# Delta-rule scan: turned inverses of levels 2 to 5 by products with exchanged operands instead of transposes

## What was changed

At each level the kernel has the turned inverse `XT` and the masked product `W_`. Exchanging the operands of the second product gives its transpose, so the turned inverse of the next level is now made by a second set of products of 64x64 from the same two tiles, right behind the first set, and the transposes are left for level 1 alone. A product writes to the half of the partitions that its output column picks, so the turned inverse lies in another arrangement at odd levels than at even ones (`turned_at`), and `lower` and `inverse_at` follow it. ScalarE copies both parities out in one instruction of 128x1024 instead of two of 128x512.

```diff
--- before.py
+++ after.py
@@ -318,7 +318,8 @@
         ArbT = chunked("arb_t", 28)
         NT_ = chunked("n_t", 40)
         X = chunked("inv", 44)
-        XT = chunked("inv_t", 48)
+        XT_both = place("inv_t", [P, 16, CH], at=48 * KB)
+        XT = [XT_both[:, 8 * par:8 * par + 8, :] for par in range(2)]
         W_ = chunked("w_lev", 52)
         AakT = chunked("aak_t", 64)
         CY = chunked("cy", 68)
@@ -1014,6 +1015,12 @@
                     act.wait_ge(rw["xt_psum"], 10 * a + 2 * l + par + 1)
                     nc.scalar.activation(flat(XT[par]), PS[:, 4 + par, :], ACT.Copy).then_inc(rw["xt_out"], 1)
 
+                def both_turned_out(a, l):
+                    act.wait_ge(rw["xt_psum"], 10 * a + 2 * l + 2)
+                    nc.scalar.activation(XT_both[:, :, :].rearrange("p (q v m) s -> p q v (m s)", q=2, v=2),
+                                         PS[:, 4:6, :].rearrange("p v (q c) -> p q v c", q=2), ACT.Copy
+                                         ).then_inc(rw["xt_out"], 2)
+
                 def raw_out(a, i, dst):
                     act.wait_ge(rw["m_psum"], 5 * a + i)
                     for par in range(2):
@@ -1037,8 +1044,7 @@
                             raw_out(a, 3, ArbT)
                         if l == 2:
                             raw_out(a, 4, ArkT)
-                        for par in range(2):
-                            xt_out(a, l, par)
+                        both_turned_out(a, l)
                         if a:
                             if l == 1:
                                 square(0)
@@ -2010,9 +2016,21 @@
             def lower(par, l, a):
 
                 for n, hf, half, al in tiles():
-                    mm = nc.tensor.matmul(PS[al, 2 * par + hf, n // 2 * CH:(n // 2 + 1) * CH], NT_[par][half, n, :],
-                                          X[par][half, n, :], start=True, stop=True)
+                    o, _ = turned_at(l, n, hf)
+                    mm = nc.tensor.matmul(PS[o, 2 * par + hf, n // 2 * CH:(n // 2 + 1) * CH], NT_[par][half, n, :],
+                                          X[par][half, inverse_at(l, n, hf), :], start=True, stop=True)
                 mm.then_inc(rw["w_psum"], 1)
+
+            def inverse_at(l, n, hf):
+
+                return 2 * (n // 2) + (turned_at(l - 1, n, hf)[0].start // CH if l > 1 else n % 2)
+
+            def turned_at(l, n, hf):
+
+
+                m, q = n // 2, n % 2
+                here, there = (q, hf ^ q) if l % 2 else (hf ^ q, q)
+                return slice(CH * here, CH * here + CH), 2 * m + hf if l == 1 else 4 * there + m
 
             def turn_x(par):
 
@@ -2042,7 +2060,6 @@
                                 gate(2 * a + 1)
                         else:
                             lower(par, l, a)
-                            turn_x(par)
                     if l == 1:
                         pe.wait_ge(rw["g_out"], 2 * a + 2)
                         products(BT, RT, 6, 1)
@@ -2058,13 +2075,23 @@
                         pe.wait_ge(rw["w_out"], 10 * a + 2 * (l - 1) + par + 1)
                         pe.wait_ge(rw["xt_out"], 10 * a + 2 * (l - 1) + par + 1)
                         for n, hf, half, al in tiles():
-                            xt, w = XT[par][al, 2 * (n // 2) + hf, :], W_[par][al, 4 * hf + n // 2, :]
-                            dst = PS[half, 2 * par + n % 2, n // 2 * CH:(n // 2 + 1) * CH]
+                            o, i = turned_at(l, n, hf)
+                            xt, w = XT[par][o, i, :], W_[par][o, 4 * hf + n // 2, :]
+                            dst = PS[half, 2 * par + o.start // CH, n // 2 * CH:(n // 2 + 1) * CH]
                             if l < LEVELS - 1:
                                 mm = nc.tensor.matmul(dst, xt, w, start=True, stop=True)
                             else:
                                 mm = nc.tensor.matmul(dst, w, xt, start=True, stop=True)
                         mm.then_inc(rw["p_psum" if l < LEVELS - 1 else "xf_psum"], 1)
+                    if l < LEVELS - 1:
+                        for par in range(2):
+                            for n, hf, half, al in tiles():
+                                o, i = turned_at(l, n, hf)
+                                to, _ = turned_at(l + 1, n, hf)
+                                c = (4 * par + n // 2) * CH
+                                mm = nc.tensor.matmul(PS[to, 4 + o.start // CH, c:c + CH], W_[par][o, 4 * hf + n // 2, :],
+                                                      XT[par][o, i, :], start=True, stop=True)
+                            mm.then_inc(rw["xt_psum"], 1)
 
             def values(a):
```

## The program it belongs to

```python
def wkv7_scan(r, decay, k, v, a, b):
    def step(S, inp):
        r_t, w_t, k_t, v_t, a_t, b_t = inp
        sa = jnp.einsum('bhij,bhj->bhi', S, a_t)
        S = (S * w_t[:, :, None, :] + sa[..., None] * b_t[:, :, None, :]
             + v_t[..., None] * k_t[:, :, None, :])
        return S, jnp.einsum('bhij,bhj->bhi', S, r_t)
    ...

# in the first layer, with 16 heads of 64 and 256 tokens:
y = wkv7_scan(rh, decay, kh, vh, -kk, kk * ah)
```

## The kernel as it stood

| | before |
|---|---|
| median of 3 runs | 694.05 us (687.0 to 694.5) |
| profiled execution, its time | 693.41 us |
| its span | 691.7 us |
| mean granted TensorE clock | 0.977 |
| TensorE matmuls busy | 630.1 us (91%), 6047 instructions |
| VectorE busy | 363.7 us (53%) |
| ScalarE busy | 263.0 us (38%) |

### One profiled run, no edit

The page is one execution under the profiler, slowest core; times in us unless marked ns, Lnnn a source line. Parts: engine busy times, 40 slices in busy tenths (PEclk is TensorE's granted clock), DMA queues, the critical chain, the costliest instruction groups (busy, mean ns, idle before and its releaser), DMA issues. The chain is left out here.

```text
span 691.7 us, 13967 instructions
## 1 busy us (share of the span) xinstructions
PE 630.1 (91%) x6047; PEld 434.5 (63%) x6047; DVE 363.7 (53%) x585; ACT 263.0 (38%) x384; POOL 93.9 (14%) x128
## 2 busy tenths in 40 slices
PE   4799979999998879899999989999979989999994
PEld 4675858868867868544444359998757744444432
DVE  3893896743476495613322376577644641233326
ACT  5454552444153434222211345566643532121212
POOL 9830054021024030000000000012120000000000
PEclk9999999899999999999999999999999999999998
DMA  9960534200000118999999932543202999999911
GB/s 276 301 205 13 170 122 153 100 3 5 4 4 5 63 40 337 410 409 409 409 409 409 359 125 77 169 130 132 104 1 76 408 408 409 409 409 409 409 41 63
DMA packets 48643, 145.16 MB, mean 210 GB/s; under 512 B 4808, under 2 KB 4976, under 8 KB 48576
## 3 DMA queue, kind: packets, MB, share of 16 engines
q1 hardware_dynamic: 47696, 142.28, 54.6%
q0 software_dynamic: 880, 1.91, 1.2%
HBM read 143.11 MB, written 1.05 MB: 208 GB/s over the span
## 5 line engine op out<-in xcount | busy, mean ns | idle before, releaser
L1166 DVE TENSOR_TENSOR w_lo<-w_ring,w_hi 128x2048 fp32r<-128x2048 f32 x32 | 75.5, 2366 | 22.5 <-PE ps L1860 12.0
L707 ACT ACTIVATE w_hi<-w_ring 128x2048 fp32r<-128x2048 f32 x32 | 60.9, 1911 | 58.8 <-PE ps L1860 39.3
L1858 PE MATMUL ps<-w_hi,xa_hi 128*128 128x512 f32 x128 | 53.5, 418 | 15.0 <-DVE w_lo L1166 6.7
L1353 DVE SCALAR_TENSOR_TENSOR hact_s<-silu_s,slot_gates,ps 128x256 f32<-128x256 f32 x16 | 7.7, 480 | 105.5 <-issue 69.7
L1859 PE MATMUL ps<-w_lo,xa_hi 128*128 128x512 f32 x128 | 52.2, 407 | 0.0
L1860 PE MATMUL ps<-w_hi,xa_lo 128*128 128x512 f32 x128 | 52.1, 407 | 0.0
L678 POOL TENSOR_TENSOR att<-att,causal 128x256 f32<-128x256 f32 x16 | 14.9, 951 | 255.9 <-ACT att L1102 255.9
L2399 PE MATMUL ps<-load,xe 128*64 128x512 f32 x192 | 43.3, 596 | 4.2 <-ACT xe L812 2.6
L2412 PE MATMUL ps<-load,hs 128*64 128x512 f32 x192 | 43.3, 593 | 0.5 <-DVE y_lo L1359 0.5
L2399 PE MATMUL ps<-load,xT 128*64 128x512 f32 x192 | 43.1, 602 | 0.0
L821 ACT ACTIVATE silu_s<-ps,slot_gates 128x256 f32<-128x256 f32 x16 | 7.6, 472 | 93.4 <-issue 81.3
(11 more groups left out here) (369 smaller groups left out, 1406.5 us busy)
## 6 DMA issues: line engine op xcount, KB each, us to landing
load<-in_moe_w_gate_dram SPq DMA_DIRECT2D x48, 512.0 KB, 11.6
load<-in_moe_w_up_dram SPq DMA_DIRECT2D x48, 512.0 KB, 12.9
load<-in_moe_w_down_dram SPq DMA_DIRECT2D x48, 512.0 KB, 14.1
w_ring<-in_rw_w_rkv_dram SPq DMA_DIRECT2D x24, 512.0 KB, 7.2
w_ring<-in_moe_w_gate_dram SPq DMA_DIRECT2D x16, 512.0 KB, 12.2
w_ring<-in_moe_w_up_dram SPq DMA_DIRECT2D x16, 512.0 KB, 13.3
w_ring<-in_moe_w_down_dram SPq DMA_DIRECT2D x16, 512.0 KB, 12.0
w_ring<-in_w_kv_dram SPq DMA_DIRECT2D x16, 512.0 KB, 5.0
```

Source lines behind the costliest of these rows:

```text
L707: nc.scalar.activation(whi[n % HI][:, :, :], w_ring[n % RING][:, :, :], ACT.Copy).then_inc(hi_ready, 1)
L1166: nc.vector.tensor_tensor(wlo[n % LO][:, :, :], w_ring[n % RING][:, :, :], whi[n % HI][:, :, :].bitcast(f32), ALU.subtract).then_inc(lo_re ...
L1858: nc.tensor.matmul(dst, xh, wh, start=start, stop=False)
```

## Measured

Change in run time: +1.7%.

| | before | after |
|---|---|---|
| median | 694.27 us (4 runs, 687.0 to 695.4) | 705.35 us (4 runs, 701.95 to 707.12) |
| ratio, 95% interval | | 1.0168 (1.0134 to 1.0202) |
| span of the profiled execution | 691.7 us | 703.5 us |
| mean granted TensorE clock | 0.977 | 0.969 |
| TensorE matmuls busy | 630.1 us, x6047 | 630.6 us, x6495 |

A forecast was written before the change was run, and what follows sets the result against it. The prediction took TensorE's stream of small products to pace the scan's levels. Gains of 2 x 3 x 0.3 + 0.2 = 2.0 us, less 0.5 us for instruction supply, left 1.5 us: 692.5 us, between 687 and 696.

The forecast's parts named there:

- The exchange of work, one for one: Scan levels, per half of the heads: two transpose sets (1.16 us) go, 64 more products (about 1.1 us) come.
- The gain of 2.0 us by waits that go away: Scan levels: no 0.22 us wait for ScalarE's copy, fewer short pauses; about 0.3 us a level, 0.2 us at the last.
- The pauses booked at 0.5 us: TensorE's instruction supply in the scan: 512 products added, 64 transposes removed, 0.5 us booked as loss.
- the strongest way to a slower kernel: Scan: issue pauses grow with small products, 1.7 us per 256, so 3.4 us for 512; about 695 us; slower by over 1%: 3%.
- The second half of the heads: Last scan level there: VectorE's gated rows hold it up, TensorE already waits 1.11 us for masking, so nothing is gained.
- The range: Whole kernel time: between 687 and 696 us, since the times before differ by 7 us among themselves.

## Review

### Why the prediction was wrong

Predicted were 692.5 us with 88% for no change beyond 1%; measured were 705.35 us, 1.0168 times the kernel before. **The main cause is the supply of instructions to TensorE.** The instruction queue brings them in blocks of about 16 KB, 128 pairs of weight load and product, and in the levels of the scan a block arrives every 3.6 us or so. The change puts 64 short products where 8 long transposes were, which lifts a level from 200 to 256 pairs, from 1.56 to 2 blocks, and TensorE stands still until they are there: its pauses put down to "issue", in which it waited for nothing that the profile shows, grew from 5.0 to 19.8 us between 138 and 235 us. The whole change adds 448 pairs; 3.5 blocks at 3.6 us are 12.6 us, and by the ratio it cost 11.7 us.

- **The exchange of work, one for one: right.** The prediction priced the transposes of a level at 1.16 us and the new products at 1.1 us. TensorE's busy time went from 630.1 to 630.6 us. (From the start of one set of products to the start of the next, without a pause, it is 0.93 us.)
- **The gain of 2.0 us by waits that go away: right in kind, but worth nothing.** The 1.4 us of waits for ScalarE's copy did vanish. A wait that ends sooner gives nothing when the next instruction isn't there yet.
- **The pauses booked at 0.5 us: the step that failed.** The prediction took TensorE in the levels for an engine that is paced by its own work, and booked only 0.5 us for a slower supply of instructions. It saw 1.7 us of such pauses in the first half's levels (its rows have 0.4 us more, at the first products), and named their growth as the strongest way to a slower kernel, but scaled them by the number of products (1.7 us for 256 make 3.4 us for 512, 695 us). They don't scale so. They are what is left when the time to fetch the instructions exceeds the time to execute them. Before, the transposes kept TensorE busy with few instructions and hid most of the fetching; the change takes away that cover and adds instructions at once. The count to make was of blocks: 256 pairs a level are 2 blocks, 7.2 us, against 3.7 to 4.4 us of work for TensorE in such a level (four sets of 64 products at 0.93 to 1.1 us).
- **Shown by experiments.** In the kernel before, 64 added products a level whose results nobody reads cost 11.5 us (ratio 1.0166, 1.0114 to 1.0218), as much as the change. Eight added transposes a level at the same place, with the same 1.1 us on TensorE, cost 0.9 us (1.0013, 0.9984 to 1.0041). In the changed kernel these eight transposes cost nothing measurable (1.0159 against 1.0168 times the kernel before). What stays argued is the fetch itself: that it, and not something else at the border of a block, holds TensorE is read from the packets' spacing and number, and no run changes the fetch alone.
- **The second half of the heads.** The prediction gave the last level there nothing, since VectorE holds it up. In fact its levels lost 3.6 us against 7.4 in the first half. VectorE's gated rows may be why it lost less; no run here separates that.
- **The clock.** In the changed kernel's profile the granted clock falls to 0.66 and 0.50 of full speed (0.50 is the lower of its two levels, 1.2 GHz) in two 5 us stretches of the scan, just after pauses of about 1.9 and 2.0 us. It isn't the cause: with eight spare transposes a level added the changed kernel showed 1.00 in both stretches and took the same time, and the kernel before with 64 added products a level took the same 30.5 us for the first half's levels at 1.00. How much it cost in this one execution stays open: 60 products of level 4 took 3.45 us in the first fall and 2.41 us at 1.00 in the second half. The chunks behind the second half's levels, where the second fall lies, took 2.1 us longer.
- **The range.** It was drawn from the spread of the times before, 687 to 696 us, and from a sum whose largest risk was priced at 3.4 us at most, where the pauses grew by 14.8 us.

### What to carry to other kernels

Where TensorE runs long trains of very short matmuls, count instructions as well as time: compare the pairs of weight load and matmul in a stretch with the spacing of the instruction queue's packets in the trace. Idle time put down to "issue" at regular intervals, some of it already in the kernel before, says that this limit is touched; then one 128x128 transpose is worth more than eight 64x64 products of the same total time, and work with few instructions is close to free (here some 9 us of it cost 0.9 us, -1.1 to 2.8). Pauses of this kind are a remainder, and adding instructions doesn't raise them in proportion: it uncovers them.

### What was unexpected of the hardware

- Instruction blocks of about 16 KB came every 3.6 us in the kernel before and no faster in the changed one, though no other DMA traffic ran in that stretch (mean 5 and 4 GB/s, the instruction queue alone). In the changed kernel each began 0.6 to 1.9 us behind one of TensorE's starts.
- 256 pairs took 7.23 us from pause to pause, whether all were 64x64 products (the changed kernel) or some of them transposes (the kernel before with 64 spare products a level): the time went by the count of pairs, and the transposes' 1.16 us a level disappeared in the pauses.
- The count of blocks holds over the scan. From the first level's second product to the turning of the gated rows the profiles grew by 13.8 us with the change (3.5 blocks more, 12.6 us at 3.6 us a block), by 14.7 us when the kernel before got 64 more products a level (4 blocks, 14.4 us) and by 2.7 us when it got eight more transposes a level (half a block, 1.8 us).
- Sets of 64 products of 64x64 follow each other after 0.93 us, 15 ns a product (a set lasts 1.11 us to its last end, and each product is recorded as about 218 ns long). At that speed a block of 128 pairs lasts some 2 us, well under the time that the next one takes to come.
